# Attention outputs stored with tokens on partitions and turned by a transposing DMA, norm weights multiplied into w_out

## The chip, the cores and the metric

The kernel runs on the 8 cores of one Trainium2 chip. Each core takes two of the sixteen sequences; the cores exchange nothing. The metric is device time in microseconds of the slowest core, the median of several runs.

## What is computed

One layer of a hybrid decoder on `x` of 16 x 2048 x 1024. Three sub-layers follow each other, each with an RMS norm, a shift, a scale and a gate that come from the conditioning `c`: a SwiGLU feed-forward (F1), the mixer, and a second SwiGLU feed-forward (F2). The mixer projects its input once, runs four heads of differential attention and four heads of latent attention (MLA) under a causal mask, normalises what they give, and projects it back:

```
od = causal_block_attention(dq, dk, dv, DIFF_HEAD_DIM ** -0.5,
                            lambda p: p[:, :, 0] - lam * p[:, :, 1])
od = rmsnorm(od, diff_subln) * (1 - lam_init)          # per-head sub-layer norm
...
om = causal_block_attention(qm, km, mv, MLA_QK_DIM ** -0.5, lambda p: p[:, :, 0])
om = rmsnorm(om.reshape(B, S, MLA_WIDTH), mla_out_norm)
return jnp.concatenate([od, om], axis=-1) @ w_out
```

The part that the change touches is the last two norms and the product with `w_out`. The norm of the differential heads runs over the 128 columns of each head and has one weight vector for all heads; that of the MLA heads runs over all 512 columns.

## The kernel before

**Tiles.** A core's 4096 tokens are cut into 8 tiles of 512 (t = 0 to 7). Activations in the feed-forwards and projections lie with features on partitions: `H[s]` (two slots, 8 chunks of 128 features x 512 tokens), `uF`, `uM`, `oT`. A matmul there takes 128x128 of a weight as its stationary operand and 128x512 of an activation as its moving one. For a tile the work is F1 (`gate_up`, `down`), the mixer (`projections`, `attention`, `out_proj`), and F2. While one tile runs a feed-forward, another runs its projections and attention, so that matmuls of two tiles alternate.

**Who sets the order.** The kernel writes its operations into a graph (`Graph.op`, `Graph.dma`) with the buffers that they read and write. A planner (`schedule`) then runs a list schedule: each operation has a cost in ns and a due time `vt`, which comes from the stretch of the program (`G.seg`) it is written in; each engine takes the ready operation with the earliest due time. DMAs are priced at 1/300 ns per byte plus fixed amounts. The result is a fixed order for each of the five engines, with semaphore waits (`place_waits`, `emit`). At run time each engine goes through its order and waits where the next operation is not ready.

**Buffers.** The feed-forward and `w_out` weights come through a ring of six buffers `wf` (128x2048 in bfloat16, 512 KB), handed out in the order in which the program is written. The first use of a weight loads it in float32 from the input with a converting DMA from GpSimd's queue and stores the bfloat16 copy in DRAM (`s_gu`, `s_dn`, `s_out`); later uses load that copy by a DMA from SP. All other DMAs are SP's. Three psum banks (`fb`) rotate in program order for the feed-forward and the out projection; three (`mb`) for attention scores.

**The attention's end.** For the differential heads the outputs lie in `onat` (the memory of `uM`, float32, tokens on partitions), for the MLA heads in `onatm` (the memory of `lat`, bfloat16). `ssq` holds the sums of squares, `orr` the 20 reciprocal roots per token (TENSOR_SCALAR on VectorE, Ln and Exp on ScalarE). Then, for each of the 8 heads: VectorE multiplies the head by its `orr` columns into a buffer `bt` (`btmp`, four of them); TensorE transposes the four 128x128 blocks through `ident` (in `cm`) into a psum bank of `mb`; ScalarE moves the bank into `oT[:, h]` and multiplies with the norm's weight, a per-partition column of `gsm`.

**The out projection.** `out_proj` takes the four `w_out` buffers and, for each of 8 output chunks, accumulates 8 heads into one bank of `fb`; VectorE adds the gated result to `H`. In the program `out_proj` of tile t stands behind the gate and up projection of another tile's feed-forward and ahead of that one's down projection (`ro`), and its due time lies well behind the end of attention t for t = 0 to 6; for t = 7 attention is due to end at 14.6 and the out projection to begin there.

The helpers issue everything, so the profile names line 313 for nearly all instructions; the rows below are told apart by the names of the tiles.

Of the kernel before, what the change touches and what calls it, by code (L numbers as in the profile page):

```python
# [10 lines left out]
BF16 = mybir.dt.bfloat16  # L11
I32 = mybir.dt.int32
AF = mybir.ActivationFunctionType
ALU = mybir.AluOpType
# [47 lines left out]
class Graph:  # L62
# [46 lines left out]
        for s in self.segs:  # L109
            s.append(o)  # L110

    def dma(self, eng, stream, nbytes, r=(), w=(), after=None, **kw):
        o = Op(len(self.ops), eng, "dma_start", kw, 950.0 if eng == "pool" else 60.0)
        o.dma = True
        o.nbytes = nbytes
        o.dsem = stream
        last = self.streams.get(stream)
        if self.group is not None and last is not None and last.grp is self.group:
            o.grp = self.group
        else:  # L120
            o.grp = self.group if self.group is not None else [0, []]
        base = last.grp[0] if last is not None else 0
        o.grp[0] = base + 16
        o.grp[1].append(o)
        self._link(o, r, w)
        if last is not None:
            self._dep(o, last, "order")
        if after is not None:
            self._dep(o, after, "raw")
        self.streams[stream] = o  # L130
        return o
# [228 lines left out]
def build():  # L360
# [5 lines left out]
    def scratch(name, shape, dt):  # L366
        return nc.dram_tensor(name, list(shape), dt).ap()
# [18 lines left out]
    s_h = scratch("s_h", [NT, 128, 4096], F32)  # L386
    s_u = scratch("s_u", [NT, 128, 4096], BF16)
    s_uq = scratch("s_uq", [2, 128, 1536], BF16)
    s_k = scratch("s_k", [2, 8, 128, 1536], BF16)
    s_v = scratch("s_v", [2, 8, 128, 12 * VW], BF16)  # L390

    with contextlib.ExitStack() as es:
# [10 lines left out]
        def tile(name, shape, dt):  # L403
            return sb(name, shape, dt), Res(name)
# [28 lines left out]
        uF1 = mix[:, 14392:18488].rearrange("p (k n) -> p k n", k=8)  # L433
        uF1R = [Res(f"uF1_{k}") for k in range(NK)]
        oT = sb("oT", [128, 8, 512], BF16)
        oTR = [Res(f"oT{h}") for h in range(8)]
        qm = sb("qm", [128, 4, 512], BF16)
        qmR = [Res(f"qm{h}") for h in range(4)]
        ptiles = Rot([tile(f"pt{i}", [128, 512], BF16) for i in range(6)])
# [14 lines left out]
        accr = Rot([tile("ar0", [128, 512], F32R)])  # L454
        accrm = Rot([tile("ar1", [128, 512], F32R)])
        sqt = Rot([tile(f"sq{i}", [128, 512], F32) for i in range(2)])
        btmp = Rot([tile(f"bt{i}", [128, 512], BF16) for i in range(4)])

        PSALL = es.enter_context(nc.psum_tensor("psall", [128, 4096], F32))
        PS = [PSALL[:, i * 512:(i + 1) * 512] for i in range(8)]  # L460
# [42 lines left out]
        def MM(bank, out, lhsT, rhs, start, stop, r=(), **kw):  # L503
            n = free(out)
            return G.op("pe", "matmul", max(57.0 if n > 16 else 25.0, n * 0.4175 + 2.0), r=r, w=[PR[bank]], out=out, lhsT=lhsT, rhs=rhs, start=start, stop=stop, **kw)

        def ACTI(out, in_, func, r, w, ps=False, **kw):
            n = free(out)
            c = (62 if ps else 131) / 1.2 + n / 1.2 * 0.998 - (0 if ps else 0)
            for key in ("scale", "bias"):  # L510
                if key in kw and not isinstance(kw[key], float):
                    c += 93
            o = G.op("act", "activation", c, r=r, w=w, out=out, in_=in_, func=func, **kw)
            o.table = TABLES.get(func)
            return o

        def TT(out, in0, in1, op, r, w, eng="dve", fast=False):
            n = free(out)
            c = n * 2.2 + 80 if eng == "pool" else n / (1.92 if fast else 0.96) + 69
            return G.op(eng, "tensor_tensor", c, r=r, w=w, out=out, in0=in0, in1=in1, op=op)  # L520

        def TS(out, in0, s1, s2, op0, op1=None, r=(), w=(), eng="dve", rate=1.92):
            n = free(out)
            c = n * 0.9 + 80 if eng == "pool" else n / rate + 75
            kw = dict(out=out, in0=in0, scalar1=s1, scalar2=s2, op0=op0)
            if op1 is not None:
                kw["op1"] = op1
            return G.op(eng, "tensor_scalar", c, r=r, w=w, **kw)
# [10 lines left out]
        class Ring:  # L539
# [1 line left out]
                self.name, self.bufs, self.res, self.seen = name, bufs, res, seen  # L541
                self.i = 0

            def load(self, src, scr, key, cols=2048, reuse=True, after=None):
                i = self.i % len(self.bufs)
                self.i += 1
                buf, res = self.bufs[i], self.res[i]
                if key not in self.seen:
                    self.seen[key] = Res(f"scr{key}")
                    G.dma("pool", f"{self.name}c{i}", 128 * cols * 4, w=[res], after=after, out=buf[:, 0:cols], in_=src[:, 0:cols])  # L550
                    if reuse:
                        G.dma("sp", f"{self.name}s{i}", 128 * cols * 2, r=[res], w=[self.seen[key]], out=scr[:, 0:cols], in_=buf[:, 0:cols])
                else:
                    G.dma("sp", f"{self.name}{i}", 128 * cols * 2, r=[self.seen[key]], w=[res], out=buf[:, 0:cols], in_=scr[:, 0:cols])
                return buf, res
# [4 lines left out]

        def wv(buf, k=8):
            return buf[:, 0:k * 256].rearrange("p (k n) -> p k n", k=k)

        def prologue():
            load_x(0, A, 4)
# [224 lines left out]

        s_hR = [[Res(f"sh{t}_{k}") for k in range(2)] for t in range(NT)]
        s_uR = [Res(f"su{t}") for t in range(NT)]

        def spill(t, s):
            for i, (st, ks, cs) in enumerate(halves(f"sp{s}")):
# [115 lines left out]
        def attention(t):  # L911
# [74 lines left out]
            TS(orr[:, 16:20], ssq[:, 16:20], 1.0 / 512, EPS, ALU.mult, ALU.add, r=ssqR[4:8], w=[orrR])  # L986
            ACTI(orr[:], orr[:], AF.Ln, [orrR], [orrR])
            ACTI(orr[:], orr[:], AF.Exp, [orrR], [orrR], scale=-0.5)
            for h in range(8):
                ob, obR = btmp.next()  # L990
                o3 = ob[:].rearrange("p (q d) -> p q d", q=4)
                if h < 4:
                    TT(o3, onat[:, h, :, :], orr[:, h * 4:h * 4 + 4].unsqueeze(2).broadcast_to([128, 4, 128]), ALU.mult, [uMR[2 * h], uMR[2 * h + 1], orrR], [obR])
                    g = gsm[:, 0:1]
                else:
                    TT(o3, onatm[:, :, h - 4, :], orr[:, 16:20].unsqueeze(2).broadcast_to([128, 4, 128]), ALU.mult, latR[0:4] + [orrR], [obR])
                    g = gsm[:, 6 + h - 4:7 + h - 4]
                bk = mb.next()
                psb = PS[bk].bitcast(BF16)
                for q in range(4):  # L1000
                    G.op("pe", "transpose", 57.0, r=[obR, cmR], w=[PR[bk]], out=psb[:, q * 128:(q + 1) * 128], in_=ob[:, q * 128:(q + 1) * 128], identity=ident)
                ACTI(oT[:, h, :], psb[:, 0:512], AF.Identity, [PR[bk], gsmR], [oTR[h]], ps=True, scale=g)

        def out_proj(t, s):
            b = t // 4
            for j in range(4):
                buf, res = wf.load(w_out[j], s_out[j], ("out", j))
                for c in range(2):
                    m = 2 * j + c
                    bk = fb.next()  # L1010
                    for h in range(8):
                        MM(bk, PS[bk], wv(buf)[:, h, c * 128:(c + 1) * 128], oT[:, h, :], h == 0, h == 7, [res, oTR[h]])
                    evac(STT(H[s][:, m, :], PS[bk], SC[:, 1, 2, b, m:m + 1], H[s][:, m, :], ALU.mult, ALU.add, [PR[bk], scR[1][2], HR[s][m]], [HR[s][m]]))


# [218 lines left out]
```

How the kernel before makes its waits and increments, by code:

```python
            def run(ename, eng):  # L305
                for o in self.order[ename]:
                    waits = [(dsem[p.dsem], p.dval) if p.dma else (esem[p.eng], p.tick) for _, _, p in o.waits]
                    fold = None
                    if waits and not o.dma:
                        fold = waits.pop()
                    for sem, val in waits:
                        eng.wait_ge(sem, val)
                    ins = getattr(eng, o.fn)(**o.kw)
                    if fold is not None:
                        ins._wait_ge(*fold)
                    if o.dma:
                        ins.then_inc(dsem[o.dsem], 16)
                    elif o.inc:
                        ins.then_inc(esem[ename], 1)
                if ename == "sp":
                    last = {}
                    for p in finals:
                        last[p.dsem] = max(last.get(p.dsem, 0), p.dval)
                    for name, val in last.items():
                        eng.wait_ge(dsem[name], val)
```

## Time and profile before

| | us |
|---|---|
| runs, median (three: 2885.83, 2877.90, 3078.88) | 2885.83 |
| span of the profiled execution, slowest core | 2873.0 |
| spans of the eight cores | 2844.9 to 2873.0 |
| TensorE busy (15649 matmuls) | 2703.4 |
| VectorE busy | 1548.8 |
| ScalarE busy | 1195.1 |
| GpSimd busy | 601.3 |

The span runs from the first to the last instruction of the core; no other time of the profiled execution is given. DMA moved 517 MB in it, at a mean of 180 GB/s. "Busy" counts an engine's instructions in the union of their times; a matmul's row has a length that includes its pipeline, so the distance between the starts of two neighbours is the pace.

### The profile page before, as it was taken

The numbers are of one execution on the slowest core, as the hardware profiler recorded it, in microseconds if no ns is written. First come the engines' busy times: TensorE is split into PE (matmuls) and PEld (weight loads), VectorE is DVE, ScalarE is ACT, GpSimd is POOL, SyncE is SP. The second block draws the span as 40 slices with busy tenths as digits, with TensorE's granted clock in tenths as the row PEclk, the third lists the DMA queues.
The fourth block names the chain that finished last, engine by engine and source line by source line (L and its number), as shares of the span: only waits on it lengthen the run. The fifth ranks groups of instructions, "written<-read, shape, count | busy, mean of one in ns | idle before, by whom it ended". The sixth has DMA issues, their size and how long they took to land.

```text
span 2873.0 us, 39752 instructions; the slowest of 8 cores (2844.9 to 2873.0 us)
## 1 busy us (share of the span) xinstructions
PE 2703.4 (94%) x15649; PEld 1346.0 (47%) x15649; DVE 1548.8 (54%) x3005; ACT 1195.1 (42%) x1970; POOL 601.3 (21%) x565
## 2 busy tenths in 40 slices
PE   3989889799989989999999999999999999999998
PEld 1444344444544445544554544545444554455443
DVE  2432665956556535466434456877558457543543
ACT  3210423533634245442544651534463574466411
POOL 1111221412034220250203311060230221220110
PEclk8999999999999999999999999999999999999999
DMA  9788977887986795464444546557355445344353
GB/s 206 143 148 205 250 176 223 215 260 220 247 212 217 176 220 198 140 229 147 153 165 138 196 141 208 170 166 235 115 185 185 134 138 209 106 136 168 118 188 112
DMA packets 150763, 517.09 MB, mean 180 GB/s; under 512 B 15536, under 2 KB 32304, under 8 KB 141104
## 3 DMA queue, kind: packets, MB, share of 16 engines
q1 hardware_dynamic: 133296, 453.39, 48.0%
q0 software_dynamic: 17280, 61.15, 13.7%
q8 instruction: 124, 2.03, 0.3%
q14 instruction: 63, 0.52, 0.1%
HBM read 479.89 MB, written 95.73 MB: 200 GB/s over the span
## 4 chain that ended last, share of the span: by engine, by line
PE 77%; DVE 11%; DMA 8%; ACT 2%; issue 1%; POOL 1%; SPq 0%; DVEq 0%; POOLq 0%
PE psall L313 77%; DVE mt L313 2%; DVE bt L313 1%; DVE nt L313 1%; DVE h L313 1%; DMA mix<-w_ada 1%; DMA wf<-w_dn 1%; DMA mt<-pos 1%; DMA wf<-w_gu 1%; DMA s_dn<-wf 1%; DVE pt L313 1%; DVE junk L313 1%; DMA h<-xT 1%; DMA wf<-s_gu 1%; DVE mix L313 1%
## 5 line engine op out<-in xcount | busy, mean ns | idle before, releaser
L313 PE MATMUL psall<-uF,wf 128*128 128x512 bf16 x5280 | 1429.8, 384 | 36.7 <-DMA wf<-w_gu 13.7
L313 PEld LDWEIGHTS psall<-uF,wf 128*128 128x128 bf16 x5280 | 507.4, 99 | 563.3 <-issue 48.1
L313 ACT ACTIVATE pt<-psall 128x512 bf16<-128x512 f32 (+3 forms) x896 | 488.2, 559 | 510.5 <-PE psall L313 507.5
L313 PE MATMUL psall<-actv,wf 128*128 128x512 bf16 x2640 | 693.2, 380 | 5.8 <-DMA wf<-w_dn 5.5
L313 DVE SCALAR_TENSOR_TENSOR ft<-ft,psall 128x512 f32<-128x512 f32 x352 | 240.1, 684 | 417.9 <-ACT ft L313 417.2
L313 ACT ACTIVATE ft<-psall 128x512 f32<-128x512 f32 x352 | 209.5, 596 | 591.2 <-PE psall L313 588.2
L313 PEld LDWEIGHTS psall<-actv,wf 128*128 128x128 bf16 x2640 | 251.4, 98 | 258.9 <-DMA wf<-w_dn 7.8
L313 PE MATMUL psall<-mix,pt 128*128 128x129 bf16 x3264 | 340.0, 221 | 25.9 <-DVE pt L313 18.9
L313 PEld LDWEIGHTS psall<-mix,pt 128*128 128x128 bf16 x3264 | 251.6, 98 | 222.4 <-DVE pt L313 35.3
L313 DVE SCALAR_TENSOR_TENSOR h<-psall,SC,h 128x512 f32<-128x512 f32 x192 | 143.3, 748 | 371.9 <-PE psall L313 371.6
L313 DVE TENSOR_TENSOR actv<-ft,psall 128x512 bf16<-128x512 f32 x330 | 225.8, 684 | 182.2 <-PE psall L313 179.9
L313 PE MATMUL psall<-uM,wm 128*128 128x512 bf16 x896 | 295.6, 386 | 7.7 <-ACT uM L313 4.7
L313 POOL TENSOR_TENSOR sq<-h 128x512 f32<-128x512 f32 x175 | 193.5, 1112 | 419.6 <-DVE h L313 403.3
L313 POOL TENSOR_TENSOR ac<-h 128x512 f32<-128x512 f32 x25 | 29.1, 1164 | 926.3 <-DVE h L313 785.2
L313 PE MATMUL psall<-mix 128*128 128x512 bf16 (+1 forms) x576 | 209.7, 370 | 1.3 <-ACT mix L313 1.2
L313 POOL TENSOR_TENSOR ac<-ac,sq 128x512 f32<-128x512 f32 x150 | 202.2, 1348 | 9.1
L313 DVE TENSOR_TENSOR nt<-h,rs 128x512 f32<-128x512 f32 x192 | 148.2, 793 | 30.5 <-ACT rs L313 20.7
L313 PEld LDWEIGHTS psall<-uM,wm 128*128 128x128 bf16 x896 | 88.2, 99 | 118.6 <-issue 8.9
L313 ACT ACT_TABLE_LOAD x108 | 138.6, 1283 | 2.8 <-PEq L361 1.1
L313 PE MATMUL psall<-oT,wf 128*128 128x512 bf16 x512 | 125.4, 383 | 4.7 <-DMA wf<-w_out 3.3
L313 PE MATMUL psall<-wm,uM 128*128 128x256 bf16 x512 | 124.4, 273 | 0.0
L313 PE MATMUL psall<-mix,wf 128*128 128x512 bf16 x528 | 121.7, 383 | 0.0
(98 smaller groups left out, 2044.5 us busy)
## 6 DMA issues: line engine op xcount, KB each, us to landing
wf<-s_gu SPq DMA_DIRECT2D x307, 512.0 KB, 4.9
wf<-s_dn SPq DMA_DIRECT2D x104, 512.0 KB, 3.8
wm<-s_in SPq DMA_DIRECT2D x63, 512.0 KB, 4.9
wf<-w_gu POOLq DMA_DIRECT2D x44, 512.0 KB, 10.4
s_gu<-wf SPq DMA_DIRECT2D x44, 512.0 KB, 9.0
wf<-s_dn SPq DMA_DIRECT2D x52, 384.0 KB, 4.1
s_h<-h SPq DMA_DIRECT2D x16, 1024.0 KB, 7.7
h<-s_h SPq DMA_DIRECT2D x16, 1024.0 KB, 7.6
```

What stands on the lines that cost most here:

```text
L313: ins = getattr(eng, o.fn)(**o.kw)
```

## The change

The heads are no longer transposed by TensorE. Each tile's normalised outputs are written to a DRAM scratch `s_o` in bfloat16, one row of 1024 features per token, in two halves of 512 columns: the differential heads from a new buffer `onb`, the MLA heads from `onatm`, which VectorE scales in place. Just ahead of the out projection two DMAs of the transposing kind bring the halves back into `oT` with features on partitions. The norm weights are no longer applied to `oT`: when a `w_out` buffer is loaded for the first time, VectorE multiplies its rows by them (`scale_out`), before the copy in DRAM is stored. The four buffers `bt` go.

```diff
-    def dma(self, eng, stream, nbytes, r=(), w=(), after=None, **kw):
-        o = Op(len(self.ops), eng, "dma_start", kw, 950.0 if eng == "pool" else 60.0)
+    def dma(self, eng, stream, nbytes, r=(), w=(), after=None, fn="dma_start", **kw):
+        o = Op(len(self.ops), eng, fn, kw, 950.0 if eng == "pool" else 60.0)
...
+    s_o = scratch("s_o", [NT, 512, 1024], BF16)
...
-        oTR = [Res(f"oT{h}") for h in range(8)]
+        oTR = [Res(f"oT{h}") for h in range(2)]
...
-        btmp = Rot([tile(f"bt{i}", [128, 512], BF16) for i in range(4)])
+        onb, onbR = tile("onb", [128, 4, 4, 128], BF16)
...
-            def load(self, src, scr, key, cols=2048, reuse=True, after=None):
+            def load(self, src, scr, key, cols=2048, reuse=True, after=None, fix=None):
...
                     G.dma("pool", f"{self.name}c{i}", 128 * cols * 4, w=[res], after=after, out=buf[:, 0:cols], in_=src[:, 0:cols])
+                    if fix:
+                        fix(buf, res)
...
+        def scale_out(buf, res):
+            for k in range(8):
+                g = gsm[:, 0:1] if k < 4 else gsm[:, 2 + k:3 + k]
+                TS(wv(buf)[:, k, :], wv(buf)[:, k, :], g, None, ALU.mult, r=[res, gsmR], w=[res])
...
+        s_oR = [[Res(f"so{t}_{i}") for i in range(2)] for t in range(NT)]
...
-            for h in range(8):
-                ob, obR = btmp.next()
-                o3 = ob[:].rearrange("p (q d) -> p q d", q=4)
-                if h < 4:
-                    TT(o3, onat[:, h, :, :], orr[:, h * 4:h * 4 + 4].unsqueeze(2).broadcast_to([128, 4, 128]), ALU.mult, [uMR[2 * h], uMR[2 * h + 1], orrR], [obR])
-                    g = gsm[:, 0:1]
-                else:
-                    TT(o3, onatm[:, :, h - 4, :], orr[:, 16:20].unsqueeze(2).broadcast_to([128, 4, 128]), ALU.mult, latR[0:4] + [orrR], [obR])
-                    g = gsm[:, 6 + h - 4:7 + h - 4]
-                bk = mb.next()
-                psb = PS[bk].bitcast(BF16)
-                for q in range(4):
-                    G.op("pe", "transpose", 57.0, r=[obR, cmR], w=[PR[bk]], out=psb[:, q * 128:(q + 1) * 128], in_=ob[:, q * 128:(q + 1) * 128], identity=ident)
-                ACTI(oT[:, h, :], psb[:, 0:512], AF.Identity, [PR[bk], gsmR], [oTR[h]], ps=True, scale=g)
+            so = s_o[t].rearrange("(q p) n -> p q n", p=128)
+            for h in range(4):
+                TT(onb[:, :, h, :], onat[:, h, :, :], orr[:, h * 4:h * 4 + 4].unsqueeze(2).broadcast_to([128, 4, 128]), ALU.mult, [uMR[2 * h], uMR[2 * h + 1], orrR], [onbR])
+            G.dma("sp", "os0", 524288, r=[onbR], w=[s_oR[t][0]], out=so[:, :, 0:512], in_=onb[:].rearrange("p q h d -> p q (h d)"))
+            for q in range(4):
+                v = onatm[:, q, :, :].rearrange("p h d -> p (h d)")
+                TS(v, v, orr[:, 16 + q:17 + q], None, ALU.mult, r=latR[0:4] + [orrR], w=latR[0:4])
+            G.dma("sp", "os1", 524288, r=latR[0:4], w=[s_oR[t][1]], out=so[:, :, 512:1024], in_=onatm.rearrange("p q h d -> p q (h d)"))

         def out_proj(t, s):
             b = t // 4
+            for i in range(2):
+                G.dma("sp", f"ol{i}", 524288, r=[s_oR[t][i]], w=[oTR[i]], fn="dma_start_transpose", out=oT[:, 4 * i:4 * i + 4, :], in_=s_o[t][:, 512 * i:512 * i + 512])
             for j in range(4):
-                buf, res = wf.load(w_out[j], s_out[j], ("out", j))
+                buf, res = wf.load(w_out[j], s_out[j], ("out", j), fix=scale_out)
...
-                        MM(bk, PS[bk], wv(buf)[:, h, c * 128:(c + 1) * 128], oT[:, h, :], h == 0, h == 7, [res, oTR[h]])
+                        MM(bk, PS[bk], wv(buf)[:, h, c * 128:(c + 1) * 128], oT[:, h, :], h == 0, h == 7, [res, oTR[h // 4]])
```

## Rows read from the trace of the kernel before

**Rows 1.** The cores: span, mean granted TensorE clock.
```profile
core 5: 2873.0 us, clock 0.980
```

**Rows 2.** The page, part 1: busy time of the engines.
```profile
PE 2703.4 (94%) x15649; PEld 1346.0 (47%) x15649; DVE 1548.8 (54%) x3005; ACT 1195.1 (42%) x1970; POOL 601.3 (21%) x565
```

**Rows 3.** Busy time by stretch: from:to, length, engines, granted clock, DMA share, GB/s.
```profile
540.00:600.00 60.00, 46.98 (x286) 23.06 (x284) 37.01 (x54) 27.91 (x43) 28.94 (x27) 0.86 0.87 241
600.00:1080.00 480.00, 455.98 (x2635) 227.70 (x2633) 269.95 (x540) 193.23 (x320) 123.32 (x121) 0.99 0.83 222
1080.00:2640.00 1560.00, 1529.75 (x9214) 785.96 (x9212) 894.48 (x1780) 757.22 (x1269) 340.60 (x282) 1.00 0.51 167
2640.00:2720.00 80.00, 80.00 (x498) 41.50 (x497) 41.06 (x73) 43.35 (x71) 4.13 (x4) 1.00 0.35 117
```

**Rows 4.** Groups by line and form: busy us, mean ns of one, idle before.
```profile
L313 ACT ACTIVATE oT<-psall,con 128x512 bf16<-128x512 bf16 x64 | 41.7, 687 | 31.0 <-PE psall L313 30.8
L313 PE MATMUL psall<-cm,bt 128*128 128x128 bf16 x256 | 28.7, 230 | 13.4 <-DVE bt L313 12.3 <-DVE modT L313 1.1
```

**Rows 5.** What PE waited for: us in total, times, longest us.
```profile
PE psall L313 <- DVE bt L313: 12.3, 13, 3.3
PE psall L313 <- DMA wf<-w_ada: 7.9, 3, 4.4
PE psall L313 <- DMA wf<-s_gu: 6.2, 4, 3.6
```

**Rows 6.** Timeline at tile 7's end of attention: start us, us, instruction, count.
```profile
2676.25 8.58 PE L313 MATMUL psall<-uF,wf 128*128 128x512 bf16 x39
...
2683.39 2.50 DVE L313 TENSOR_TENSOR bt<-uM,orr 128x512 bf16<-128x512 f32 x4
...
2684.67 0.39 PE L313 MATMUL psall<-cm,bt 128*128 128x128 bf16 x4
...
2684.89 0.59 PE L313 MATMUL psall<-uF,wf 128*128 128x512 bf16 x2
...
2685.98 0.81 PE L313 MATMUL psall<-uF,wf 128*128 128x512 bf16 x3
```

**Rows 7.** Tile 0's end of attention: the transposes, and VectorE's products (min/median/max ns).
```profile
563.05 1.97 PE L313 MATMUL psall<-cm,bt 128*128 128x128 bf16 x16
...
L313 DVE TENSOR_TENSOR bt<-lat,orr x4: 1521/1746/5117, 564.1 to 572.2; 128x512 bf16<-128x512 bf16 x4
```

**Rows 8.** Busy time at the ends of attention 0 and 1, columns as in rows 3.
```profile
550.00:580.00 30.00, 17.94 (x144) 9.88 (x143) 25.41 (x32) 11.37 (x17) 21.17 (x18) 0.72 1.02 285
...
838.00:860.00 22.00, 17.21 (x99) 7.95 (x98) 18.98 (x25) 5.93 (x10) 18.34 (x14) 1.00 0.66 192
```

**Rows 9.** The chain that ended last, two pieces: start us, us, what.
```profile
557.54 16.43 DVE bt L313 x8
...
818.39 12.24 DMA wf<-w_out
```

**Rows 10.** DMA issues: KB each, median us to landing; last two between 550 and 580.
```profile
wf<-s_gu SPq DMA_DIRECT2D x307, 512.0 KB, 4.9
...
wf<-s_out SPq DMA_DIRECT2D x28, 512.0 KB, 3.7
...
s_k<-mix SPq DMA_DIRECT2D x6, 1024.0 KB, 5.8
...
wf<-w_out POOLq DMA_DIRECT2D x4, 512.0 KB, 9.4
...
wf<-s_gu SPq DMA_DIRECT2D x4, 512.0 KB, 15.6
...
wf<-w_ada POOLq DMA_DIRECT2D x1, 512.0 KB, 17.4
```

**Rows 11.** Small VectorE groups by form, columns as in rows 4.
```profile
L313 DVE TENSOR_TENSOR pt<-pt,cm 128x128 bf16<-128x128 bf16 x128 | 36.7, 302 | 12.8 <-ACT pt L313 12.5
...
L313 DVE COPY mix<-mix 64x512 bf16<-64x512 bf16 x16 | 8.6, 537 | 0.4
...
L313 DVE TENSOR_SCALAR con<-con 128x1 f32<-128x1 f32 x1 | 0.2, 153 | 17.2 <-DMA con<-consts 17.2
```

## The prediction

> **What bounds the kernel now.** I read the cores first: the slowest is core 5, at a mean granted clock of 0.98 [rows 1]. Then the share of busy time: TensorE (PE) is busy for 2703.4 of 2873.0 us [rows 2]. The table by stretch says where the other 170 us are: 13 of the 60 between 540 and 600, 24 between 600 and 1080, only 30 in the long stretch from 1080 to 2640, none from 2640 to 2720; most of the rest lies before 540 [rows 3]. Up to 1080 us the kernel shares its bound with DMA (share 0.83 to 0.87), after that PE bounds it alone. Two things follow: an instruction taken from PE is worth its full pace after 1080 us, and a new wait in PE's order costs its full length wherever nothing else stands in that order.
>
> The profiled span is 2873.0 us; the median of the three runs shown is 2885.8, the fastest 2877.9. The profile gives no other time for its own execution, so I make the sum on the span and carry the difference over to the median.
>
> **What goes from PE.** 256 transposes (8 tiles x 8 heads x 4). Their mean of 230 ns [rows 4] is not the price, as consecutive ones overlap; the pace is. At tile 7 four of them begin at 2684.67 and the next matmul at 2684.89, so 55 ns each [rows 6]: 256 x 0.055 = 14.1 us. Those of tile 0 ran where the granted clock was 0.72 [rows 8]: sixteen take 1.97 us, 0.123 each [rows 7], which adds 32 x 0.068 = 2.2. Together **-16.3 us**.
>
> **What goes in waits.** PE stood 12.3 us waiting for `bt`, the normalised heads [rows 5]: an in-order PE cannot pass a transpose whose input is late, and in tile 0 DVE took 1.5 to 5.1 us for a product [rows 7] that takes 0.62 in tile 7 (four in 2.50 [rows 6]). **-12.3 us**; bounds 0 (what stands behind the transposes waits for the same DVE) and 28 (these and the 16.4 us that the chain spends on `bt` in tile 0 [rows 9]). The wait that is late next is the out projection's for `oT`, below.
>
> **What goes from ACT and DVE.** 64 evacuations of 687 ns leave ACT [rows 4]; PE did not wait for them in any row of size, so they are worth nothing by themselves. On DVE four products of 512 columns per tile keep their form (into `onb`) and four become scalings in place: nothing, as in tile 7 both kinds fitted beside PE's matmuls.
>
> **The moved step, tiles 0 to 6.** Per tile SP issues two stores and two transposing loads, 512 KB each, all on the queue that brings the weights. The out projection of these tiles stands far behind the end of their attention (tile 0's chain on `bt` ends near 574, its out projection's weights are waited for from 818 on [rows 9]), so the latency is hidden by that distance. What can show is the queue: SP issues in order, a load that waits for its store's landing holds the weight loads behind it, and on the queue a long transfer holds the next. The cover: one weight buffer feeds 16 matmuls at 0.216 us (39 in the 8.42 us before the first transpose [rows 6]), 3.46 us; five buffers ahead are 17.3 us, less 4.9 for a load's own landing [rows 10] leaves 12.4. No row shows a transposing load. From below it is a plain one on this queue, 3.7 us (`s_out`); from above the slowest load of 512 KB in tile 0's crowd, 17.4 us (`w_ada`) [rows 10]. I take 5 us, nearest to `wf<-s_gu`, 4.9, of the same size, direction and queue. Two of them are 10 us, under 12.4: **0 us**.
>
> On this price the Trainium skill has two rules that disagree. Its page "Advanced Engine Details and Errata", section X-Bar Transpose (TRN2), says that such DMAs are as fast as ordinary ones; by it the sum stands. Its page "VectorE: DVE Perf Modes", section The three transpose paths, gives 1309 ns for one 128x128 block; sixteen blocks one after another would be an estimated 21 us a load, and the result would be the first rival below. No row here decides between them.
>
> **Tile 0's crowd.** There the DMA engines were already full (share 1.02 at 285 GB/s between 550 and 580 [rows 8]), and PE waited for `w_ada` loads, 7.9 us in all [rows 5]. Four transfers of 512 KB are 2.1 MB, at 285 GB/s 7.4 us. Bounds 0 and 7.4; I take **+4 us**, as the loads' half comes behind those waits. The same in tile 1 stands beside a share of 0.66 [rows 8] and costs nothing.
>
> **Tile 7, where nothing lies between.** The psum banks `fb` and the weight buffers are handed out in the order in which the program is written, and the down projection of the other block (F2.6) comes behind the out projection in both, so it cannot fill in. From the rows [rows 6]: four products from 2683.39 end at 2685.9; store issue 0.3; store landing L1; load issue 0.3; load landing L2. For L1 the bounds are 3.7 (512 KB plain) and 5.8 (1 MB in rows of 1 KB, `s_k<-mix`, the same shape of row) [rows 10]; I take 4.5. L2 is 5. The first half of `oT` is there at 2696.0. Without the transposes PE's last six gate and up matmuls end at 2684.67 + 6 x 0.216 = 2686.0 (they stand in three groups between transposes; the first and the last are shown): PE stands for 10.0 us. Heads 0 to 3 of three banks (12 matmuls, 2.6 us) then run to 2698.6. The second half: four scalings at an estimated 0.5 us (between 0.30 and 0.54 [rows 11]) end at 2687.9, then the same 10.1, 2698.0: no second wait. Where PE stood for 13 of 60 us the granted clock was 0.86 [rows 3], 8 us lost to it; for 10 us in one piece I take 2. **+12 us**. Bounds: 7.9 with two landings of 3.7; 10 + 1.3 + 12.4 + 17.4 = 41 with 5.8 and 17.4 and the second load behind the first. The norm that follows is hidden as before by 38 us of down projection (176 x 0.216).
>
> **w_out scaled in place, once.** Four buffers x 8 products of 128x256 in bfloat16 stand between landing and first use. Bounds for one: 0.15 us (a one-column scaling of `con`) and 0.54 (the copy of 64x512); I take 0.30, nearest to the 128x128 bfloat16 products [rows 11], so 2.4 us a buffer. The first stands on the chain that ended last (12.2 us on `wf<-w_out` [rows 9]). For the other three DVE waits in its order for a landing of 9.4 us [rows 10], and behind stand evacuations whose banks PE needs; the ring's lead hides most. I take **+5 us**; bounds 2.4 and 17 (4 x 8 x 0.54).
>
> **Sum.** -16.3 - 12.3 + 0 + 4 + 12 + 5 = -7.6: a span of 2865.4, on the median 2885.8 - 7.6 = **2878 us**. The schedule is made anew from the planner's costs, in which a transposing load is priced like a plain one, so the order on all engines shifts a little; I have no row for that.
>
> **Rivals.**
> *Slow transposing loads hold the weight queue* (slower). At 17.4 us each a pair takes 34.8. Where PE runs the feed-forward alone, that is 22.4 over the cover of 12.4; where every second matmul is another tile's, the cover is 5 x 6.9 - 4.9 = 29.6 and 5.2 are over. Tiles 0 to 6 give 36 to 157 us, tile 7 another 29 (41 in place of 12): 2943 to 3064. It decides from 6 us a load at the one cover and from 15 at the other. For it: the queue also brings nearly every weight, and SP waits in order. Against it: tile 0's weight loads on this queue landed in 15.6 us in the worst crowd [rows 10]. The skill's 1309 ns rule would bring just this.
> *Only tile 7 is longer.* Loads of 8 to 14 us: the others stay hidden, tile 7 costs 5 to 20 more: 2883 to 2898.
> *The wait moves.* PE's 12.3 us for `bt` come back at the next thing DVE is late with; between 838 and 860 DVE was busy for 18.98 of 22 us [rows 8]: 2890.
> *Faster.* The planner finds work for tile 7's gap, `w_out` and tile 0 cost their lower bounds, and the wait is worth its upper one: -16.3 - 28 + 2.4 = -42, 2844. Against: the order of banks and buffers.
>
> **How the numbers follow.** Forecast 0.45, slow loads 0.18, only tile 7 0.15, the wait moves 0.12, faster 0.10. About 2%, 58 us, is what a measurement of this kernel tells from no change. Over 2% faster is beyond every sum here: 0.03. Over 2% slower (above 2943.5) is nearly all of the slow loads: 0.17. Within: 0.80. The range runs from just above the faster rival, 2848, to where the slow loads begin, 2945; that leaves out 0.05 below and 0.15 above.
>
> **What would show it.** Right: no `psall<-cm,bt` group and no `oT` evacuations; transposing loads that land in about 5 us; a PE gap of about 10 us before the first `oT` matmul of tile 7; PE's busy time down by some 15 to 28 us; PE's waits for `wf<-s_gu` small as before (6.2 us [rows 5]). Wrong: weight loads that land in over 15 us beside the transposing loads in every tile, with PE's waits on `wf` in the tens or hundreds; or tile 7's gap under 3 us, with a time near 2850.

## The result, and the profile after

The kernel after ran in 2900.85 and 2903.0 us, the kernel before beside it in 2873 to 2886: a ratio of **1.0083 [1.0054, 1.0112]**, 24 us more, where 2878 (8 less) had been forecast. Where one half of the chip (a die, four cores) was slowed, whatever the kernel, that run is left out of the times and ratios and that die out of the mean spans, here and below, except for two runs of e4, with one die some 30 us longer than the other, which its row still holds. The profiled execution of after took 2900.85 us, with a span of 2899.3 on core 1.

The first lines of after's page, and its slowest core among the cores:

```profile
span 2899.3 us, 39232 instructions; the slowest of 8 cores (2877.9 to 2899.3 us)
...
PE 2696.7 (93%) x15393; PEld 1332.9 (46%) x15393; DVE 1547.6 (53%) x3037; ACT 1149.5 (40%) x1902; POOL 602.8 (21%) x565
...
DMA packets 192489, 533.83 MB, mean 184 GB/s; under 512 B 49072, under 2 KB 74032, under 8 KB 182832
```

The change did what it says: 256 matmuls fewer than in [rows 2], 68 instructions of ACT fewer, 32 of DVE more (the scalings of `w_out`). The span is longer by 26.3 us, PE's busy time shorter by only 6.7, where the prediction had named 15 to 28 as a sign of being right: PE stands more. The mean granted clock of the eight cores also fell, from 0.982 to 0.976, which over the span is an estimated 16 us at most (a lower clock costs nothing while PE stands). The packets under 512 B rose from 15536 to 49072, by 2096 for each transposing load.

The table by stretch, core 1 (columns of [rows 3], which these lines answer line by line):

```profile
540.00:600.00 60.00, 45.34 (x264) 21.16 (x263) 32.63 (x60) 19.76 (x30) 28.39 (x27) 0.83 1.05 249
600.00:1080.00 480.00, 445.35 (x2508) 220.71 (x2506) 272.74 (x557) 183.25 (x302) 121.93 (x119) 0.96 0.83 222
1080.00:2640.00 1560.00, 1520.54 (x9006) 773.36 (x9005) 891.20 (x1779) 723.78 (x1216) 344.30 (x284) 1.00 0.55 173
2640.00:2720.00 80.00, 67.95 (x455) 36.57 (x453) 28.62 (x64) 37.24 (x69) 0.00 (x0) 0.91 0.43 126
```

PE's time without work is 1.6 us more in the first stretch, 10.6 in the second, at a granted clock of 0.96 in place of 0.99, 9.2 in the long one, and 12.1 in the last, where it had stood for none. In the long stretch PE ran 208 matmuls fewer, 160 of them the transposes of five tiles: freed of some 8.8 us of work (at 0.055 each), it stood 9.2 us longer, so next to nothing was gained there.

What PE waited for, core 1 (columns of [rows 5]):

```profile
PE psall L313 <- DVE pt L313: 26.2, 26, 5.8
...
PE psall L313 <- DMA wf<-w_ada: 12.7, 3, 6.4
PE psall L313 <- DMA oT<-s_o: 12.0, 1, 12.0
PE psall L313 <- DMA wf<-s_gu: 11.8, 8, 3.4
PE psall L313 <- POOL ar L313: 10.1, 7, 4.8
PE psall L313 <- DMA wm<-s_in: 9.1, 2, 6.9
```

The waits for `bt` (12.3 us) are gone, and other names have taken their place. Only one wait has the name of the round trip, 12.0 us, once: tile 7. The wait for the projection weights `wm` is less plain: nothing of the change writes `wm`. On 7 of the 8 cores it is 4.2 to 11.3 us long between 545 and 870 us; in the kernel before there is none there on any core.

The transposing loads themselves, in after's view of the tile `oT` (min/median/max of an issue in ns, first and last start) and in its DMA issues:

```profile
L313 SPq DMA_TRANSPOSE oT<-s_o x16: 1946/6334/10665, 578.8 to 2709.9; - x16
...
DMA to landing us min/median/max: 4.2/8.8/18.0
...
wf<-s_gu SPq DMA_DIRECT2D x307, 512.0 KB, 5.0
```

Two numbers must be kept apart. The landing is 8.8 us at the median. The issue is 6.3 us at the median, up to 10.7, in which SP issues nothing else; a plain issue of a weight load takes 0.3 at the median (at most 1.9). SP around the end of attention 0 (start us, us, instruction, count):

```profile
578.76 8.68 SPq L313 DMA_TRANSPOSE oT<-s_o  x1
587.54 2.13 SPq L313 DMA_DIRECT2D wf<-s_gu  x2
589.76 6.25 SPq L313 DMA_TRANSPOSE oT<-s_o  x1
596.11 2.83 SPq L313 DMA_DIRECT2D wm<-s_in  x3
```

The `wm` loads are issued only when the second transposing issue is over. PE needs them long before it needs `oT`, whose first matmul starts at 846.1:

```profile
608.87 1.89 PE L313 MATMUL psall<-uM,wm 128*128 128x512 bf16 x4 [6.91 <-DMA wm<-s_in]
```

Tile 7, on DVE, SP and PE of core 1:

```profile
2701.39 0.69 DVE L313 TENSOR_TENSOR onb<-uM,orr 128x512 bf16<-128x512 f32 x1
...
2703.99 0.68 DVE L313 TENSOR_TENSOR onb<-uM,orr 128x512 bf16<-128x512 f32 x1
```

```profile
2704.74 0.39 SPq L313 DMA_DIRECT2D s_o<-onb  x1
2705.22 0.46 SPq L313 DMA_DIRECT2D s_o<-lat  x1
2707.64 4.71 SPq L313 DMA_TRANSPOSE oT<-s_o  x2
```

```profile
2699.63 1.03 PE L313 MATMUL psall<-uF,wf 128*128 128x512 bf16 x4
2712.71 16.41 PE L313 MATMUL psall<-oT,wf 128*128 128x512 bf16 x64 [12.05 <-DMA oT<-s_o]
```

PE stops at 2700.66 and goes on at 2712.71. Of these 12.05 us, 4.0 are DVE's products (to 2704.67, the last one, with the scalings of the MLA heads between them), 3.0 the store until SP can issue the load, 5.1 the load.

### The profile page after: what moved, and what is told of

It reads as the page before. It is cut to its first block, busy times and chain, and to the rows that moved or that the text cites. A ratio compares the mean times of both kernels' runs of the same rounds, so it can differ in the third digit from the quotient of the medians.

```text
span 2899.3 us, 39232 instructions; the slowest of 8 cores (2877.9 to 2899.3 us)
## 1 busy us (share of the span) xinstructions
PE 2696.7 (93%) x15393; PEld 1332.9 (46%) x15393; DVE 1547.6 (53%) x3037; ACT 1149.5 (40%) x1902; POOL 602.8 (21%) x565
## 2 busy tenths in 40 slices
DMA packets 192489, 533.83 MB, mean 184 GB/s; under 512 B 49072, under 2 KB 74032, under 8 KB 182832
## 4 chain that ended last, share of the span: by engine, by line
PE 72%; DVE 12%; DMA 11%; ACT 2%; issue 1%; SPq 1%; POOL 0%; DVEq 0%; POOLq 0%
PE psall L313 72%; DVE mt L313 3%; DMA wf<-w_gu 2%; DMA wf<-s_gu 2%; DVE nt L313 2%; DMA uM<-s_u 1%; DVE pt L313 1%; DVE h L313 1%; DMA mix<-w_ada 1%; DMA mt<-pos 1%; DVE lat L313 1%; DMA s_gu<-wf 1%; DVE junk L313 1%; SPq L313 1%; DVE mix L313 1%
## 5 line engine op out<-in xcount | busy, mean ns | idle before, releaser
L313 PE MATMUL psall<-uF,wf 128*128 128x512 bf16 x5280 | 1414.6, 384 | 45.4 <-DMA wf<-w_gu 16.3
L313 PE MATMUL psall<-actv,wf 128*128 128x512 bf16 x2640 | 676.4, 380 | 0.1
L313 PE MATMUL psall<-uM,wm 128*128 128x512 bf16 x896 | 271.2, 388 | 24.4 <-DMA wm<-s_in 9.1
```

The costliest lines, as they stand in the source:

```text
L313: ins = getattr(eng, o.fn)(**o.kw)
```

## Experiments

Each kernel is compared with the kernel before on the same chip, by the ratio of run times and by the mean of the cores' spans; before itself has a mean span of 2865.4 to 2872.8 us from one occasion to another. "Means" are these differences; they carry 1 to 2.5 us of uncertainty. That of after is taken against 2866, the mean of before on later occasions, because beside after only one execution of before was profiled (mean span 2862.1). Since the slowest of eight cores sets a run's time, the means resolve more than the ratio does.

| run | ratio, 95% | mean span against before, us |
|---|---|---|
| after | 1.0083 [1.0054, 1.0112] | +23 |
| e1_plain_loads | no interval: one run, 2892.9 us | +13.7 |
| e2_no_round_trip | 1.0016 [1.0002, 1.0030] | +1.9 |
| e3_no_scaling | 1.0083 [1.0061, 1.0106] | +16.7 |
| e4_tile7_on_pe | 1.0086 [1.0053, 1.0119] | +15.6 |
| e5_no_trip_no_scaling | 0.9993 [0.9981, 1.0006] | -4.8 |
| e6_deferred_loads | 1.0078 [1.0054, 1.0103] | +20.2 |
| e7_planner_only | 1.0030 [1.0019, 1.0042] | +6.4 |
| e8_no_trip_heads_apart | 0.9988 [0.9976, 1.0000] | -4.9 |
| e9_tiles07_on_pe | 1.0013 [1.0000, 1.0025] | +4.1 |
| e10_mixed | 1.0009 [0.9993, 1.0024] | +0.5 |
| e11_loads_from_act | no interval: two runs, 2988 us | +89 |
| e12_same_order_cut | 0.9989 [0.9975, 1.0003] | -3.4 |
| e13_no_trip_own_buffer | 0.9935 [0.9887, 0.9984] | -14.1 |
| e14_before_own_buffer | 0.9937 [0.9896, 0.9978] | -14.9 |
| e17_own_buffer_again | 0.9954 [0.9941, 0.9968] | -14.3 |
| e16_own_buffer_cut | 0.9941 [0.9921, 0.9961] | -18.2 |
| e18_own_buffer_cut_banks | 0.9931 [0.9915, 0.9948] | -21.9 |

### What the parts of the change cost: e1, e2, e3

e1: after with plain loads of the same size in place of the transposing ones.

```diff
-                G.dma("sp", ..., fn="dma_start_transpose", out=oT[:, 4 * i:4 * i + 4, :], in_=s_o[t][:, 512 * i:512 * i + 512])
+                G.dma("sp", ..., out=oT[:, 4 * i:4 * i + 4, :], in_=s_o[t].rearrange("(q p) n -> p q n", p=128)[:, :, 512 * i:512 * i + 512])
```

> The changed kernel with the two transposing loads as plain DMAs of the same bytes (the heads are not turned, so the projection's input has tokens on partitions); the planner prices both alike, so the order on every engine is the same. Theory A (the transposing form itself costs: SP is held 1.9 to 10.7 us by each issue, weight loads behind it come late, and tile 7's gap is longer): the ratio to before falls from 1.008 to between 1.001 and 1.004, SP's issue falls to 0.4 us each, PE's waits for wm<-s_in and wf<-s_gu near the ends of attention go. Theory B (the extra bytes and the order made anew cost, not the form): it stays between 1.006 and 1.009.

9 us came off the mean. The one run, 2892.9 us, is about 1.006 of before and lies between the ranges of the two theories; the signs of theory A are there. The view of `oT` in e1, core 1:

```profile
L313 SPq DMA_DIRECT2D oT<-s_o x16: 360/378/967, 569.4 to 2690.0; - x16
...
DMA to landing us min/median/max: 3.6/9.3/17.8
```

A plain load lands no sooner (9.3 us at the median, against 8.8), but its issue takes 0.4 us and not 6.3. The waits for `wm` between 545 and 870 shrank from a mean of 7.0 us over the cores to 1.2. So a transposing load costs by its issue, and what it delays is what stands behind it on SP. Plain loads also make fewer small packets (16048 under 512 B), which could be the cause instead; e11 below tells the two apart.

e2: after with DVE's products and scalings written straight into `oT`, no store and no load; the scaling of `w_out` stays. e3: after without that scaling.

```diff
-                TT(onb[:, :, h, :], onat[:, h, :, :], ...)
+                TT(oT[:, h, :].rearrange("p (q d) -> p q d", q=4), onat[:, h, :, :], ...)
...
-                TS(v, v, orr[:, 16 + q:17 + q], ...)
+                TS(oT[:, 4 + q, :], v, orr[:, 16 + q:17 + q], ...)
```
```diff
-                buf, res = wf.load(w_out[j], s_out[j], ("out", j), fix=scale_out)
+                buf, res = wf.load(w_out[j], s_out[j], ("out", j))
```

> The changed kernel without stores and loads of the heads: VectorE writes the scaled outputs straight into oT, not turned. This leaves the turning out and shows what taking the transposes off PE is worth alone. My sum (16 us of PE time and 12 us of waits): 0.990 to 0.993. Rival (the waits move to the next thing DVE is late with): 0.994 to 0.997. If the order made anew is itself worse, as theory B has it: 1.000 or more.

> The changed kernel without the scaling of w_out (the norm weights are left out). My sum: 5 us less than the changed kernel, a ratio to before of 1.006 to 1.007. Rival (the DVE waits for the landings hold evacuations four times): 0.999 to 1.004, and the PE waits of 5.8 us for pt and 3.4 us for actv near 860 are gone.

Without the round trip the mean falls by 21 us; it is the main cost. The ratio of 1.0016 is in the third range, that of a worse order. Without the scaling the mean falls by 6, though the ratio stayed where it was, outside both ranges. What DVE waited for between 818 and 880 us, in after, core 1:

```profile
DVE wf L313 <- DMA wf<-w_out: 12.8, 3, 8.5
```

In the same stretch PE waited once for `pt`, 5.8 us, and once for `actv`, 3.4, both from DVE; in e3 neither wait is there. This is the in-order cost: DVE stands at a scaling whose weight has not landed, and attention's masks stand behind it.

### Is the cost at two places: e4, e9

e4 leaves tile 7 on the way of before (transposes on PE); e9 tiles 0 and 7.

```diff
+            if t == 7:        # e9: if t in (0, 7):
+                for h in range(8):
+                    ...
+                        G.op("pe", "transpose", 57.0, r=[obR, cmR], w=[PR[bk]], ...)
+                    ACTI(oT[:, h, :], psb[:, 0:512], AF.Identity, [PR[bk]], [oTR[h]], ps=True)
+                return
...
-            for i in range(2):
+            for i in range(0 if t == 7 else 2):
```

> The changed kernel with tile 7 alone turned by PE as before (through onb's memory, four buffers; w_out keeps the weights). Theory A1 (tile 7's gap of 12 us and the lower clock behind it are over half of the loss): 1.002 to 1.004. Theory A2 (the loss lies in tiles 0 to 6, where SP is held): 1.006 to 1.009.

> The changed kernel with tiles 0 and 7 turned by PE as before, tiles 1 to 6 by DMA. Theory G (what the round trip costs lies in the DMA-crowded stretch behind tile 0 and in tile 7's gap; for tiles 2 to 6 it costs nothing): 1.002 to 1.004, and PE's wait of 7 to 9 us for wm<-s_in behind tile 0 goes. Rival (the stretch behind tile 0 is long because of the scaling and the order alone): 1.005 to 1.007.

e4 took 7.4 us off the mean and nothing off the ratio. Both hold the two runs named above, at 2922 and 2923 us; the other seven, at 2889 to 2900, give a ratio of about 1.006 and a mean of +13, so 10 us off. e9 took 19 off the mean and 0.7% off the time, with no wait for `wm` on any core between 545 and 870. The expectation of e9 that placed the cost there held, with a time even below its range. So tile 7 costs 7 to 10 us, tile 0 some 9 to 11, and tiles 1 to 6 together about 2 (e9 against e2, though e9 keeps the transposes of two tiles).

e10 puts these together: tiles 0 and 7 on PE with the norm weights in the evacuation, tiles 1 to 6 by DMA, `w_out` scaled only at tile 1 from its bfloat16 copy, and each head's product tracked by itself. Expected was 0.997 to 1.000 if both losses go, 1.002 or more if not. It gave 1.0009 [0.9993, 1.0024]: the losses are nearly gone, and what is left of the change gains nothing on before.

### Two remedies that don't help: e6, e11

e6: the loads of tiles 0 to 6 wait until five pieces of the other tile's feed-forward are done, to get out of tile 0's crowd.

```diff
+                if fp == 5:
+                    mark[0] = G.ops[-1]
...
-                out_proj(t, s)
+                out_proj(t, s, mark[0])     # after=mark[0] on the loads of t < 7
```

> The changed kernel with the transposing loads of tiles 0 to 6 tied to the middle of the gate and up projection ahead of their out projection, some 40 us ahead of need and far behind the end of attention. Theory D (the loads cost because SP is held just when the next tile's uM and w_in loads are due): 8 to 12 us less than the changed kernel, a ratio of 1.004 to 1.006, and PE's waits for wm<-s_in go. Rival (SP held anywhere costs the same, or the bytes cost): 1.007 to 1.010.

The theory of a badly placed load fell. The waits for `wm` went, but the time did not change: the wait came back at the weights that now stood behind the loads (`wf<-s_gu`, over the eight cores 21.0 us at the mean against 7.2 in after). PE on core 0 of e6 between 545 and 870, where one transposing issue held SP for 22.6 us:

```profile
PE psall L313 <- DMA wf<-s_gu: 28.7, 3, 22.8
```

e11: the loads issued by ACT (`G.dma("act", ...)`).

> The changed kernel with the transposing loads issued by ScalarE in place of SP. Theory D2 (SP held by the issue is the cost behind tile 0; an issue is long only because SP's queue is full): issues of about 2 us on ScalarE's own queue, PE's wait for wm<-s_in behind tile 0 goes, 1.004 to 1.006. Rival (the holder just changes, ScalarE's evacuations and exponentials come late): 1.008 or more, issues of 6 us and more.

The view of `oT` in e11, core 3, its slowest:

```profile
L313 ACTq DMA_TRANSPOSE oT<-s_o x16: 1776/5254/27220, 578.7 to 2800.0; - x16
...
DMA to landing us min/median/max: 4.7/13.5/37.5
```

An issue now holds ACT, for up to 27.2 us, and ACT is worse to hold than SP: attention's exponentials stand behind it. The holder changes, the holding stays. With SP free the waits for `wm` between 545 and 870 are gone (0.3 us on one core, none on the others), though e11 makes as many small packets as after, 49072. PE on core 1 at the place where it had stood for 6.91 us in after:

```profile
585.30 0.82 PE L313 MATMUL psall<-uF,wf 128*128 128x512 bf16 x3 [0.65 <-DVE ft L313]
585.96 1.03 PE L313 MATMUL psall<-uM,wm 128*128 128x512 bf16 x4
```

So these waits come from SP being held, and not from the packets.

### Where the transposes' 16.3 us and the waits' 12.3 went: e5, e7, e8, e12, e13

e5: e2 without the scaling of `w_out`, so that transposes, their waits and evacuations are gone and nothing has come. e7: before, with the planner told that a transpose costs 1 ns; the work is that of before, only the order is made anew.

```diff
-                    G.op("pe", "transpose", 57.0, ...)
+                    G.op("pe", "transpose", 1.0, ...)
```

e12: before with its order kept on every engine, and the transposes struck from it after planning; ACT copies each product into `oT`.

```diff
         G.schedule()
+        G.cut()      # drops the transposes from PE's order; their readers wait for the product instead
```

> The changed kernel without stores and loads of the heads (VectorE writes them into oT, not turned) and without the scaling of w_out: the removal of the transposes alone. Theory C (PE's saved time comes back as waits, because the next tile's input and the DVE products, not PE's length, end the stretches between two attentions; the scaling costs about 7 us): 0.997 to 1.000. My old sum (16 us of PE time and 12 us of waits are saved, the scaling costs 5): 0.990 to 0.992.

> The kernel before, with the same instructions, where only the planner is told that a transpose takes 1 ns in place of 57: the order of all engines is made anew, the work is the same. Theory E (the order's luck moves the time by several us, enough to hide 6 to 10 us of PE time): outside 0.998 to 1.002. Rival (the order made anew is worth nothing by itself): within it.

> The kernel before with its planned order kept on every engine and the 256 transposes cut out of PE's order after planning; ScalarE evacuates the heads from SBUF straight into oT (not turned). Theory H (PE's transposes partly filled time in which the next inputs were not there yet): 0.995 to 0.998, 6 to 14 us. My old sum (28 us of PE time and waits are saved once the order is not made anew): 0.989 to 0.992.

The forecast's -28.6 would be a ratio of 0.990. e5 gave 0.9993 and e12 0.9989: 3 to 5 us, as theory C had it for e5, and less than either side had expected of e12. e7 shows that a new order alone can cost 6 us (theory E); e5 is 11 us better than that kernel with transposes and an order of its own, and 5 better than before. e12 shows where a part returns. Tile 3 on PE, in before (core 5) and in e12 (core 1):

```profile
1684.14 2.32 PE L313 MATMUL psall<-uF,wf 128*128 128x512 bf16 x10
1686.94 3.83 PE L313 MATMUL psall<-uM,wm 128*128 128x512 bf16 x17 [0.48 <-DMA uM<-s_u]
```

```profile
1667.82 11.53 PE L349 MATMUL psall<-uF,wf 128*128 128x512 bf16 x52
1681.80 5.51 PE L349 MATMUL psall<-uM,wm 128*128 128x512 bf16 x17 [2.45 <-DMA uM<-s_u]
```

PE comes to the next tile's projection sooner and finds its `uM` not yet loaded, because `uM` is the memory in which the attention outputs lie until DVE has read them. The wait grew by 1.97 us, and the 17 matmuls behind it took 1.68 more (granted clock 0.68 there, 1.00 in before, so partly the lower level): 3.65, where 32 transposes at 0.055 were 1.76. Over the eight cores, between 545 and 2720, PE's waits for `uM` went from 0.6 us at the mean in before to 6.7 in e12, and all its waits from 65.9 to 73.8.

e8: e2 with each head's `oT` tracked by itself, so that the out projection waits for single heads. e13: e8 with the differential outputs in bfloat16 in a buffer of their own, so that `uM` can be loaded at once.

```diff
-        onat = uM[:].rearrange("p k n -> p (k n)").bitcast(F32).rearrange("p (h q d) -> p h q d", h=4, q=4)
...
-        onb, onbR = tile("onb", [128, 4, 4, 128], BF16)
+        onat = sb("onb", [128, 4, 4, 128], BF16)
+        onR = [Res(f"on{k}") for k in range(8)]
```

> The run without the round trip (with the scaling of w_out), where each head's product has a dependency of its own, so that the four products that read uM's memory run back to back and the next tile's uM load is issued earlier. Theory F (PE's saved time went into waits for uM<-s_u, 5 to 8 us over tiles 2 to 6, because the products that free uM are spread out): 4 to 6 us less than that run, a ratio of 0.999 to 1.000. Rival (those waits move on to other inputs): 1.001 to 1.002 as before.

> The run without the round trip and with the heads' products apart (transposes gone, w_out scaled), where the differential outputs are kept in bfloat16 in onb's memory in place of uM's, so that the next tile's uM can be loaded as soon as its projections are done. Theory U (PE's saved time came back as waits for uM, whose load cannot start before the products have read its memory): PE's waits for uM<-s_u fall under 1 us, and the ratio from 0.999 to between 0.994 and 0.997. Rival (the waits move on to the next thing DVE is late with): 0.998 to 1.000.

e8 gained 7 us on e2; e13 gained 9 more, and its waits for `uM` are gone. The open question was then whether e13's gain needs the transposes gone.

### The early load of uM alone, and the cut once more: e14, e17, e16, e18

e14 is before with that buffer (in the memory of `bt`), scaled in place, the transposes kept on PE; e17 is the same kernel on another occasion.

```diff
-btmp = Rot([tile(f"bt{i}", [128, 512], BF16) for i in range(4)])
+onat = sb("on", [128, 4, 4, 128], BF16)
...
-                ob, obR = btmp.next()
+                ob, obR = onat[:, h, :, :], [onR[2 * h], onR[2 * h + 1]]
```

> The kernel before, with its transposes, where the differential outputs are kept in bfloat16 in a buffer of their own in bt's memory and both groups of heads are scaled in place; uM can be loaded early. Theory U for this kernel (PE waited only 0.5 us for uM here, the transposes filled that time): 0.997 to 1.001. Rival (the early load also shortens the stretches between attentions by letting projections start earlier): 0.990 to 0.996.

> The kernel before with the attention outputs in a bfloat16 buffer of their own, scaled in place, transposes on TensorE kept, once more on another occasion. If its gain over the kernel before is real, 0.990 to 0.996; if it belonged to the chip of that call, 0.997 to 1.001.

The first expectation's rival held, by its range: 0.9937 and 0.9954, 14 to 15 us less than before on both occasions, with all of the reference's work in it. It is the whole gain of e13. This version beats both kernels. What in it brings the gain is not shown: PE had waited only 0.6 us for `uM` in before, and besides the early load the outputs are in bfloat16, the products are in place and the order is made anew; no run takes these apart.

e16 strikes the transposes from e14's order, as e12 did from before's. e18 also drops the hand-over of the score banks by ACT's copies, which e12 and e16 had kept.

```diff
+                if p.who and p.who[0] == "ev" and o.eng == "pe" and not o.who:
+                    for a, b in olds[p.who[1:]].items():     # what the transpose itself had waited for
+                        deps[a] = deps.get(a, False) or b
+                    continue
```

> The kernel before with the attention outputs in a bfloat16 buffer of their own (the next tile's uM is loaded early), its order kept on every engine, and the 256 transposes cut out of TensorE's order: ScalarE moves each scaled head straight into oT, so heads are not turned and the output is another. The same cut in the kernel whose uM is loaded late gave 0.9989 [0.9975, 1.0003], 3 us. Theory U (what the transposes free is swallowed by the wait for the late uM load): with uM early the cut pays more, 8 to 16 us against the uncut kernel of the same call, so 0.988 to 0.991 of the kernel before. Rival V (the freed time is swallowed by whatever VectorE, ScalarE and the next load are late with, at any place): within 4 us of the uncut kernel again, 0.992 to 0.995.

> The kernel with the attention outputs in a bfloat16 buffer of their own and the 256 transposes cut from its order, as in the run before, and now also without the hand-over of the score banks through ScalarE's copies: TensorE's later products no longer wait for those copies, only the out projection does. Heads are not turned, the output is another. In the run before, the wait for these copies was 9.7 to 12.6 us on a core (the longest 4.3, ahead of a projection and not of the out projection). Theory X (the bank hand-over had swallowed what the cut freed): these waits go and the time falls by 6 to 12 us, to 0.990 to 0.992 of the kernel before. Rival Y (VectorE's own pace at the end of attention holds TensorE whatever is cut): the waits come back under ft, pt, mt or lat, and the time stays within 4 us, 0.993 to 0.996.

e16 gave 4 us on e17, as the rival had it, so the late `uM` is not the one thing that swallows the gain: it is merely late first in e12. In e16 the waits of PE rose from 59.0 to 62.9 us. e18 gave about 7 (0.9931 against 0.9954, means -21.9 against -14.3). What PE waited for between 545 and 2720, core 1, first in e17, then in e18:

```profile
PE psall L313 <- DVE on L313: 7.5, 9, 1.5
PE psall L313 <- DVE lat L313: 7.3, 9, 2.2
...
PE psall L313 <- DVE ft L313: 6.0, 7, 2.2
...
PE psall L313 <- POOL ar L313: 0.7, 2, 0.6
```

```profile
PE psall L357 <- DVE ft L357: 12.0, 9, 3.9
PE psall L357 <- POOL ar L357: 8.5, 3, 5.0
```

`on` and `lat` are what the transposes waited for (`bt` in before). Struck, these waits come back under `ft`, the feed-forward's next evacuation, and `ar`, the sums for the norm. Over the eight cores PE waited 59.0 us at the mean in e17 and 60.1 in e18: the sum of the waits did not change. Neither of the two expectations was quite met: the bank hand-over had held 3 to 4 us, not 6 to 12, and the waits went to DVE and GpSimd.

With the waits unchanged, the 14 to 16 us of the transposes themselves should still have come off. Over the six cores whose records are complete in all these runs, PE's busy time fell by less: 11.1 us from before to e12, 7.6 from e17 to e16, 8.2 from e17 to e18. The mean granted clock of these cores was lower each time: 0.982 to 0.979, 0.985 to 0.982, 0.985 to 0.982. Over the span that is an estimated 6 to 9 us at most, about what is missing. So the remaining matmuls took longer, part of the time at the lower of the two clock levels; that the new pauses are the reason is argued, not shown.

## Why the prediction was wrong

Along the runs, the mean span goes 2866 to 2873 (the order made anew, e7), down 11 (transposes, waits and evacuations gone, e5), up 7 (the scaling, e2) and up 21 (the round trip): +23 in all. The orders of these kernels differ, so a term is good to a few us. Of the 30.6 us between the forecast -7.6 and this, 24 lie in the two savings and the order, 5 in the round trip (21 for 16) and 2 in the scaling.

- **"-16.3" and "-12.3" are the steps that failed.** The pace of 55 ns was read rightly; that it is gained in full was not. With the order kept, PE gave back 3 to 4 us (e12, e16), about 7 without the bank hand-over (e18), 5 to 11 with the order remade (e5 against before and e7). The 12.3 of waits are worth nothing: struck in e12, they leave the sum of PE's waits 7.9 us higher, and in e18, against e17 with 14.7 of such waits, the sum is unchanged. Where PE waited for DVE here, the next instruction that needed DVE found it as late. Of the 16.3 the clock took a part: PE's busy time fell by only 8 to 11, at a lower mean granted clock, which the prediction had priced as a loss for tile 7 alone. The rival "the wait moves" named the move of the waits, but its 2890 kept the 16.3.
- **The order made anew** was put at nothing for want of a row: +6 in the one new order measured by itself (e7); the part of it in after can't be separated.
- **Tiles 0 to 6, latency hidden**: right. One wait of PE is named after `oT`, and it is tile 7's. The loads took 8.8 us and not 5, so two in a row were above the cover of 12.4; tiles 1 to 6 still cost only about 2.
- **Tile 0's crowd, +4**: some +9 to 11. The place was right, the means wrong. I priced 2.1 MB of transfers; what counted was SP, held for 8.68 and 6.25 us while `wm` stood behind, which no row of before could show. With plain loads 9 us of the round trip's 21 are gone (e1).
- **Tile 7, +12**: a gap of 12.05 where 10.0 was worked out, and a granted clock of 0.91 in place of 1.00 for the stretch [rows 3]. That the gap came so near is partly luck, as its terms were off in opposite ways: products 4.0 after PE's last matmul, not at the same time; store 3.0, not 4.8; load 5.1, not 5.3. Put back on PE, the tile saves 7 to 10 (e4).
- **w_out, +5**: 6 to 7 (e3; e5 against e2), by DVE's wait for landings (12.8 us) more than by the 0.28 us of a scaling, which was estimated at 0.30.
- **The rivals.** Slow loads did not come as worked out: no wait on `wf` of tens of us beside each tile's loads. That the loads hold SP came true, by their issue, and it cost at `wm` behind tile 0 alone. "Only tile 7 is longer" had the loads' time right (8 to 14) and the place wrong.

On the loads, the Trainium skill says that a transposing DMA is as fast as an ordinary one ("Advanced Engine Details and Errata", section X-Bar Transpose (TRN2)); the landings here agree, 8.8 us against 9.3 plain in the same place (e1), and of the issue that section says nothing. The Trainium skill's 1309 ns for a block of 128x128 ("VectorE: DVE Perf Modes", section The three transpose paths) had given an estimate of 21 us a load if blocks add up. That they add up is not borne out: tile 7's two loads, of sixteen blocks each, landed in 4.8 us at the median.

What stays open: how far each of e5's terms depends on its order; what in e14 brings its gain; how much of the loss is the lower clock; and a version with e14's buffer and the round trip for tiles 1 to 6, expected at 0.995 to 0.998 (e15), for which there is no measurement.

## What to carry to other kernels

A wait of a busy engine for a half-busy one is not a stock to be saved: before pricing its end, look for the next instruction that needs the same late engine, or the buffer whose memory it holds. The cheapest gain here came with such a buffer: with the outputs moved out of `uM`'s memory, which lets the next load start early, the kernel was 0.5 to 0.6% faster with every transpose kept (e14, e17), though the early load was not separated from the rest of that change. Price a DMA also by how long its issue holds the engine that issues it, and look who stands behind it there.

## What was unexpected of the hardware

- A transposing issue of 512 KB held SP for 1.9 to 10.7 us in after and up to 22.6 in e6, and ACT for 1.8 to 27.2 in e11; a plain one of the same size and place 0.4 at the median (e1). It makes about 2064 packets under 512 B (49072 in after against 16048 in e1, for 16 loads).
- In two places the granted clock was lower right after a pause of PE: after the 2.45 us wait in e12 it was 0.68 in the next 5.3 us, after tile 7's 12.05 in after 0.53 in the next 5.3 (a mix of 1.2 and 2.4 GHz); ahead of both it was 1.00, and after the 0.48 us wait in before it stayed 1.00.
- From e17 to e18, 14.7 us of waits (mean of eight cores) and 256 transposes left PE's order, and the sum of its waits stayed at 59 to 60 us.
